# A hybrid decoder layer on eight cores: four cores with 64 tokens each, tokens stationary in column groups of 32, in plain fp32

**Profile.** How to read it: one execution, slowest core, us unless ns; L and a number is a source line. 1 busy time by engine, 2 the same in 40 slices (tenths; PEclk the granted TensorE clock), 3 DMA queues, 4 the chain that set the end, 5 groups by cost and what they waited for, 6 DMA issues and landing times.

```text
span 599.5 us, 5492 instructions; the slowest of 8 cores (594.0 to 599.5 us)
## 1 busy us (share of the span) xinstructions
PE 472.1 (79%) x2084; PEld 354.1 (59%) x2084; DVE 453.5 (76%) x322; ACT 397.4 (66%) x328; POOL 71.3 (12%) x69
## 2 busy tenths in 40 slices
PE   1599999799699799977777776777787767777795
PEld 1367767687568687655555554555565545554573
DVE  2488687868697879977777777777677777777794
ACT  4486667656685689766666666676666676666774
POOL 4015120732500000001010010100101100000000
PEclk9899997889999779999999999999899999999997
DMA  8999999999999999999999999999999999999991
GB/s 244 339 334 337 330 320 341 323 345 342 340 336 341 341 333 338 341 345 343 342 337 343 338 343 340 344 339 341 323 350 339 345 342 335 335 344 340 328 283 42
DMA packets 31034, 196.11 MB, mean 327 GB/s; under 512 B 3787, under 2 KB 4539, under 8 KB 8188
## 3 DMA queue, kind: packets, MB, share of 16 engines
q1 hardware_dynamic: 30144, 194.57, 96.2%
q0 software_dynamic: 720, 0.99, 0.8%
q10 hardware_dynamic: 144, 0.21, 0.1%
HBM read 195.38 MB, written 0.63 MB: 327 GB/s over the span
## 4 chain that ended last, share of the span: by engine, by line
DMA 47%; PE 24%; DVE 15%; ACT 7%; issue 2%; SPq 2%; POOL 1%; DVEq 0%; ACTq 0%; POOLq 0%
DMA raw<-in_weights 47%; PE ps L595 16%; DVE w_lo L847 13%; ACT w_hi L437 6%; PE ps L607 2%; PE ps L616 2%; PE ps L623 2%; SPq L312 2%; POOL conv_tap L402 0%; POOL conv_acc L403 0%; DVE prev_gain L897 0%; POOL conv_acc L400 0%; PE ps L716 0%; PE ps L718 0%; PE ps L760 0%
## 5 line engine op out<-in xcount | busy, mean ns | idle before, releaser
L847 DVE TENSOR_TENSOR w_lo<-raw,w_hi 128x2048 fp32r<-128x2048 f32 x177 | 403.8, 2294 | 110.2 <-ACT w_hi L437 109.7
L437 ACT ACTIVATE w_hi<-raw 128x2048 fp32r<-128x2048 f32 x177 | 335.6, 1910 | 132.5 <-DMA raw<-in_weights 120.3
L595 PE MATMUL ps<-w_hi,ffn_op 128*128 128x512 f32 x352 | 150.1, 426 | 56.6 <-DVE w_lo L847 52.3
L595 PE MATMUL ps<-w_lo,ffn_op 128*128 128x512 f32 x352 | 141.8, 403 | 0.0
L595 PEld LDWEIGHTS ps<-w_hi,ffn_op 128*128 128x128 f32 x352 | 68.1, 194 | 93.9 <-DVE w_lo L847 52.0
L595 PE MATMUL ps<-w_hi,h_op 128*128 128x512 f32 x177 | 75.2, 425 | 32.3 <-DVE w_lo L847 30.2
L595 PE MATMUL ps<-w_hi,x_op 128*128 128x512 f32 x144 | 63.1, 438 | 20.8 <-DVE w_lo L847 20.8
L595 PEld LDWEIGHTS ps<-w_lo,ffn_op 128*128 128x128 f32 x352 | 68.4, 194 | 12.9
L595 PE MATMUL ps<-w_lo,h_op 128*128 128x512 f32 x177 | 70.5, 399 | 0.0
L595 PEld LDWEIGHTS ps<-w_hi,h_op 128*128 128x128 f32 x177 | 33.7, 191 | 55.2 <-DVE w_lo L847 37.9
L595 PE MATMUL ps<-w_lo,x_op 128*128 128x512 f32 x144 | 60.7, 421 | 0.0
(11 more groups left out here) (187 smaller groups left out, 290.6 us busy)
## 6 DMA issues: line engine op xcount, KB each, us to landing
raw<-in_weights SPq DMA_DIRECT2D x177, 1024.0 KB, 27.2
raw<-in_weights SPq DMA_DIRECT2D x27, 256.0 KB, 11.9
prev_rows<-in_x_prev SPq DMA_DIRECT2D x1, 1024.0 KB, 17.0
bias<-bias_rows POOLq DMA_DIRECT2D x4, 80.0 KB, 8.5
own_rows<-in_x_own SPq DMA_DIRECT2D x1, 288.0 KB
out_y_t<-y_out SPq DMA_DIRECT2D x2, 132.0 KB, 1.8
raw<-in_weights SPq DMA_DIRECT2D x2, 128.0 KB, 11.0
const<-in_constants ACTq DMA_DIRECT2D x1, 206.0 KB, 4.9
```

Source lines behind the costliest of these rows:

```text
L437: nc.scalar.activation(w_hi[:, c % HI], raw[:, c % RAW], ACT.Copy).then_inc(hi_ready, 1)
L595: mm = nc.tensor.matmul(out, op[:, QT * q + j, :], weight, start=q == j == i == 0, stop=q == n - 1 and cols.stop == CHUNK and i == 1)
L847: nc.vector.tensor_tensor(w_lo[:, c % RAW], raw[:, c % RAW], w_hi[:, c % HI].bitcast(F32), ALU.subtract).then_inc(lo_ready, 1)
```

**Starting point.**

- time, median of 3 runs: 611.79 us (608.99 to 612.41)
- span of the profiled execution, slowest core: 599.5 us (the time around the span is not in the profile)
- spans of the 8 cores: 594.0 to 599.5 us
- busy PE, DVE, ACT, POOL: 79%, 76%, 66%, 12%
- DMA of that core: 196.11 MB, mean 327 GB/s
- chain that ended last: DMA 47%, PE 24%, DVE 15%, ACT 7%

**Reference program.**

```python
xn = rms_norm(hp, norm_pre_mix)
q, k, v, gb, gc, hc = split(xn @ w_in)            # w_in 2048 x 4608
a = sliding_window_attention(q, k, v, sinks, bias) # 16 heads, 4 kv heads, window 128
c = gb * causal_conv3(gc * hc)                    # width 1024
hp = hp + rms_norm(concat(a, c) @ w_out, norm_post_mix)      # w_out 2048 x 2048
h = rms_norm(hp, norm_pre_ffn)
hp = hp + rms_norm((silu(h @ w_gate) * (h @ w_up)) @ w_down, norm_post_ffn)
```

**Patch.** Only the even cores work (`working`, a branch on the core's number on every engine); the odd cores run to the end with nothing to do. Each of the four takes 64 prompt tokens, 2 sample tokens and the 2 tokens before its own, and reads all weights.

The split into `w_hi` and `w_lo` is gone, with its ACT and DVE instructions: PE multiplies the chunk as it landed, in plain fp32. The tokens are the stationary operand in groups of 32: A and B are the 64 prompt tokens, C holds 2 sample tokens, the 2 tokens before and 28 columns of zeros; for the keys and values there are 4 more groups with the 128 tokens before. A chunk of 128 rows holds four quadrants of the output's columns; the product of quadrant j writes PSUM partitions 32j to 32j + 31. So a chunk of 4 x 512 columns takes 3 x 4 products, each with 32 stationary columns and 512 moving ones. The sets in their order: q (256 wide a quadrant, 2 rows of chunks in one chunk), kv (128, 4 in one), the conv's c, h and b (256), out (512), three turns of gate and up (512, 512, 384), down (512). The ring has 13 slots, and SP streams as before.

What the products leave is tokens by features in four quadrants; `turned` transposes on PE bring it back: q, kv, u, b, the normed hidden state and each turn's hidden columns. Norms work on 128 x 512 tiles, with a small product (`same_token`) that adds the squares of the four quadrants.

```diff
-OWN = SEQ // CORES
+OWN = SEQ // WORKERS
+GN = 32
+QUADS = P // GN
+FF_WIDTHS = [512, 512, 384]
+WIDTH = [256, 128, 256, 256, 256, 512] + [n for n in FF_WIDTHS for _ in range(2)] + [512]
+DEPTH = [KT] * S_DOWN + [FT]
+RING = 13
...
+        def working(engine):
+            return engine.If(engine.partition_id() % STEP == 0) if STEP > 1 else nullcontext()
...
-                    for i, weight in enumerate((w_hi[:, c % HI, cols], w_lo[:, c % RAW, cols])):
-                        mm = nc.tensor.matmul(out, op[:, QT * q + j, :], weight,
-                                              start=q == j == i == 0, stop=q == n - 1 and cols.stop == CHUNK and i == 1)
...
+                    groups = (A, B, C) + (PREVS if s_ == S_KV else ())
+                    pe.wait_ge(landed[c % RING], 16 * (c // RING + 1))
+                    for i in range(PER[s_]):
+                        k = (c - FIRST[s_]) * PER[s_] + i
+                        for g in groups:
+                            if k == 0:
+                                region_free(s_, g)
...
+                            for j in range(QUADS):
+                                at = (i * QUADS + j) * n
+                                mm = nc.tensor.matmul(acc(s_, g)[GN * j:GN * j + GN], operand(s_, g, k), ring[:, c % RING, at:at + n],
+                                                      start=opens, stop=k == last, skip_group_check=shared)
...
+                    if c == FIRST[S_OUT + 1] - 1:
+                        sum_squares(N_MIX, MIX_SUM)
+                        for g in OWNS:
+                            pe.wait_ge(hpg_ready, g + 1)
+                            for i in range(SUBS):
+                                mm = turned(ps[:, HP_BANK[g], P * i:P * i + P], hpg[:, g, P * i:P * i + P])
+                            mm.then_inc(hp_t, 1)
```

More of the change, by code:

```diff
@@ L855, in gain_block @@
-            def gain_block(b, n):
-                gain = (V_POST_MIX if n <= MT else V_POST_FFN) + MT * b
-                dve.wait_ge(sq_ready, n)
-                nc.vector.tensor_tensor(out_gain[:, MT * b:MT * b + MT], tiles(3 + b % 2, W),
-                                        over(vec[:, gain:gain + MT], W), ALU.mult).then_inc(gain_ready, 1)
-            def inverse(out, n):
-                dve.wait_ge(root_ready, n)
-                nc.vector.reciprocal(out[:], root[:]).then_inc(inv_ready, 1)
-                dve.wait_ge(inv_ready, n)
@@ L1041, in _ @@
-            for i in range(2):
-                dve.wait_ge(sq_ready, 2 * MT + i)
-                gain = vec[:, V_POST_FFN:V_POST_FFN + KT][:, last_tiles(i)]
-                nc.vector.tensor_tensor(out_gain[:, last_tiles(i)], tiles(LAST_BANKS[i], W, HALF // P), over(gain, W),
-                                        ALU.mult).then_inc(gain_ready, 1)
-            inverse(inv, 3)
-            halves = [slice(KT // 2 * i, KT // 2 * (i + 1)) for i in range(2)]
-            for part in halves:
-                nc.vector.tensor_tensor(y_out[:, part], out_gain[:, part], each(inv[:], KT // 2), ALU.mult).then_inc(y_scaled, 1)
@@ L1051, in _, with minus_max @@
-            for i, part in enumerate(halves):
-                dve.wait_ge(y_scaled, i + 1)
-                nc.vector.tensor_tensor(y_out[:, part], y_out[:, part], hp[:, part], ALU.add).then_inc(y_ready, 1)
+            def minus_max(scores, least, nsinks, sinks_, sums):
+                own.link(nc.vector.tensor_reduce(least, scores, AX.X, ALU.max))
+                own.link(nc.vector.scalar_tensor_tensor(out=least, in0=least, scalar=-1.0, in1=nsinks, op0=ALU.mult, op1=ALU.min))
+                nc.vector.tensor_tensor(sums, least, sinks_, ALU.add).then_inc(nmax_ready, 1)
@@ new lines, in normalise, with inverse @@
+            def normalise(probs, total, of_sink, n):
+                own.link(nc.vector.tensor_tensor(total, total, of_sink, ALU.add))
+                own.link(nc.vector.reciprocal(total, total))
+                nc.vector.tensor_tensor(probs, probs, over(total, n), ALU.mult).then_inc(probs_ready, 1)
+            def inverse(norm):
+                lo, hi = COLS[norm]
+                dve.wait_ge(root_ready, norm + 1)
+                nc.vector.reciprocal(rstd[:, lo:hi], root[:, lo:hi]).then_inc(rstd_ready, 1)
+                dve.wait_ge(rstd_ready, norm + 1)
@@ new lines, in gained, with scaled_gains @@
+            def gained(s_, norm, which):
+                for g in (B, C, A):
+                    done(dve, s_, g)
+                    if g == A:
+                        dve.wait_ge(squared, COLS[norm][0] + 1)
+                    nc.vector.tensor_tensor(zg[:, g], acc(s_, g), gain[:, which], ALU.mult).then_inc(zg_ready, 1)
+            def scaled_gains(bank, g_at):
+                gains_ = vec[:, V_PRE_MIX:V_PRE_MIX + KT].rearrange("p (j s) -> p j s", s=SUBS)
+                return nc.vector.tensor_tensor(by_tile(xt[:, :, GN * g_at:GN * g_at + GN], SUBS), by_quad(ps[:, bank], SUBS),
+                                               gains_.unsqueeze(3).broadcast_to([P, QUADS, SUBS, GN]), ALU.mult)
@@ new lines @@
+    for n in FF_WIDTHS:
+        parts += [gate[:, at:at + QUADS * n], up[:, at:at + QUADS * n]]
+        at += QUADS * n
+    parts.append(np.asarray(w_down)[0])
+    by_set = [chunks_of(part, s) for s, part in enumerate(parts)]
+    weights = np.concatenate([a for a in by_set if a.shape[2] == SLOT])
+    narrow = np.concatenate([a for a in by_set if a.shape[2] < SLOT])
+    gains = [np.asarray(g)[0] for g in (norm_pre_mix, norm_post_mix, norm_pre_ffn, norm_post_ffn)]
+    by_head = np.asarray(attn_sinks)[0]
```

1550 lines of the change are left out of this document (714 added, 836 removed).

**Forecast.** The kernel before was taken as bound by its DMA weight stream at 340 GB/s, the changed one by PE. Terms 15 + 489 + 34 + 8.5 + 5 + 8 = 559.5 us, plus 12.3, gave 572 us; range 545 to 650.

**Effect.** New time over old: 0.966, so faster.

The changed kernel takes 590.32 us (median of 4 runs, 587.94 to 590.44), the kernel before in the same job 612.1 us (608.99 to 617.7): 0.966 of the time, 95% interval 0.9625 to 0.970. Faster, and inside the range, but 18 us above the forecast of 572, so about half of the gain that was forecast. In a later job the changed kernel took 591.08 us and the kernel before 601.78: 0.9815 (0.977 to 0.986). The changed kernel is the same in both; the kernel before is 10 us apart, and in all four later jobs its median was 601.5 to 602.8 us. In those jobs two runs of the kernel before took 612.3 and 616.6 us, with one half of the chip at a granted clock near 0.8; whether the runs of the first job were of that kind is not on record. So the gain is 2 to 3%, and nearer to 2, where 6.5% was forecast.

What follows compares the result with a forecast made beforehand.

Steps and rivals of the forecast that it cites:

- head, with the wait behind chunk 1: Start of the kernel: PE's first product at 12.5 us, then 2.5 us of wait behind chunk 1, together 15 us.
- four quarters, at full pace: PE's products over all sets, four array quarters side by side at 0.84 ns a column: 489 us.
- clock: Half pace for 4 us at the start and again after the middle: about 5 us with the end.
- interludes: PE's transposes, attention and changes of stationary shape between the sets: 34 us, with no waits for ACT and DVE.
- middle: Between out and gate, PE waits for the norm: 8.5 us.
- end: After the last products: norm, three DVE steps and the store, 8 us.
- rivals 1 and 2: PE's products: only two quarters at a time, 1061 us, chance 0.11; or weight loads show, 617 us or more, chance 0.11.
- line 662: Row of the kernel before: plain-fp32 products in two array halves overlapped, one column long; taken as evidence for 489 us.
- rival 3: Weight stream: a core alone gets no more than 340 GB/s, 606 us in all; chance 0.05.
- Over all sets, columns times records: PE's products: 581,600 columns in 1544 records in one quarter, times 0.84 ns, gives 489 us.
- nobody else reads from the stack: Weight stream: a core alone on its HBM stack gets 415 GB/s, so its stream takes 473 us.
- Around the span lie 12.3 us: Outside the span: 611.8 - 599.5 = 12.3 us of the kernel before, added to the forecast span.

Runs made afterwards that it cites:

- two groups: Changed kernel with the third token group's products left out but for each set's first and last step (sums wrong): 578.31 us, 583.63 in a later job.

**Why the prediction was right, and where it was not.**

Core 0 of the profiled run, term by term, us:

| term | forecast | core 0 | from |
|---|---|---|---|
| head, with the wait behind chunk 1 | 15 | 15.9 | 10.71, and 5.2 between the first two rows of 96 |
| four quarters, at full pace | 489 | 494.7 | rows of L564, 505.4, less the next line |
| clock | 5 | 10.7 | rows above the full-pace time of the same form |
| instructions late | 0 | 13.1 | the six gaps ended by "issue" |
| interludes | 34 | 30.4 | all other rows and three waits of 0.34 |
| middle | 8.5 | 8.7 | 210.9 to 219.54 |
| end | 8 | 7.5 | 569.0 to 576.5 |
| sum | 559.5 | 576.5 | 4.5 us are counted twice, where rows overlap |

**What held.** PE became the bound with the four quarters side by side at 0.84 ns a column (the row of 792 records), rivals 1 and 2 do not show, and the bet on line 662 came out right. It was a bet: that row had one column and two halves, and the forecast said itself that it shows nothing of four long streams. A core alone got 420 GB/s, so rival 3 falls; the run with the odd cores streaming shows what it would have cost. Head, middle, interludes and end are each within 4 us, and ACT and DVE were far enough ahead that attention waits nowhere. The signs named in the forecast stand in the page and the trace: PE at 92%, four starts close together, a chunk every 2.58 us, SP waiting for `chunk_used`, odd cores at 7 us. DMA moved 339 GB/s over the span instead of 350 to 370, as the span is longer.

**What missed.** (1) "Over all sets, columns times records": the step priced the key and value set by its columns alone, 24 us. It took 43, since 13.1 us went to PE waiting for instructions and 3.2 to half pace in the bursts between; most of the rest is the bursts' own pace, 3.70 us for 128 records where the columns alone give 3.44. Two experiments show it: the set takes 29 us without the stream, and 28 with a quarter of the records. (2) The clock term was half of what came: 10.7 us, the key and value set's 3.2, 4.7 in the rows of the early sets and 2.8 behind the middle. (3) The sum was made for one core and the time is that of the slowest of four. One core lost 12.2 us to a slow stretch of its stream (588.7 against 576.5). The forecast had "nobody else reads from the stack" and left no margin for it; a lone core's stream is fast at its best but not steady, and why is not known. (4) "Around the span lie 12.3 us" was no cost of the kernel. In the changed kernel 590.44 - 588.7 = 1.7 us lie there, and in a run of the kernel before in a later job 600.14 - 598.3 = 1.8. The three timed runs had simply been slower than the profiled one, which was not among them, as the forecast itself noted.

The four steps give the difference: 571.8, plus 17.0 on the typical core (576.5 - 559.5), plus 12.2 for the slowest, less 10.6 around the span, is 590.4. So the forecast's error of 18 us is what is left of 29 us missed on the cores after a mistake of 10.6 us on the other side, and that is luck. With 1.8 us around the span the same terms give 561 us, and the bounds of the terms 535 to 590: the measured 590.3 would have stood at their upper end.

**What to carry to other kernels.**

Price a set of matmuls by its instructions as well as by its columns: beside a weight stream that fills the DMA engines, PE got its 256 instructions only every 6.2 us, so records that go by at less than 0.19 us per round of four quarters (an estimate: 6.2 us for 32 rounds) had to wait for instructions, and making the same products four times as wide gave 14 us back. When half of the cores stop reading, the others gain a quarter in rate (340 to 420 GB/s), but the bound moves to PE, and a ring that only just keeps up (406 GB/s used of 420) cannot win back a slow stretch: look at every core's span, and not only at the slowest. Compare a profiled execution's time with the runs' median before counting what lies between them as a cost.

**What the runs showed of the hardware that was not expected.**

- Instructions of PE come by a DMA queue of their own (q8), 16 KB at a time, and in the key and value set they came every 6.2 us beside a full stream; with the stream gone they kept up with 448 records of 128 columns, 128 in 3.7 us.
- Products of four quarters overlap even when two of a quarter stand in a row (1.29 us per 12 records, four starting at a time); with three it is 1.80, and three start at a time.
- A core's weight stream at 420 GB/s drops to 200 to 300 for tens of us. In one job this hit the same core in all four runs with two groups (core 0 took 573 to 587 us, core 4 504 to 522), and it came whether two or four cores streamed and whether 4 or 13 chunks were under way. With both cores of each pair streaming at 340 the four even cores ended within 1.0 us of each other, in the one run of that kind.
